# A hybrid decoder layer: attention by pairs of heads in plain fp32 with half tiles of fill, and the recurrence in compact 64x64 blocks

## What was changed

**Projection.** The unit of fill is a half tile: one k-tile, one half of the tokens, three matmuls. Of each quarter, first the four k-tiles of half 0, then of half 1 (in the last quarter the other way round). Half 0 goes to bank 0 or 1 by panel, half 1 always to bank 2; its panel_hi is due 28 half tiles into a panel (new semaphore s_p1). In attention wh and wl are four buffers deep and split three quarters ahead; in the recurrence two. No quarter is split at the start of a loop any more. Stores of a panel are issued while the loads of the panel two later go on. A `scale` of 1/8 goes into the emptying of the q panel.

**Attention.** 12 units a pair, each with both heads; 13 slots. Scores and output products are single plain fp32 calls per head, into two banks for scores and two halves of the partitions for the output; no splits of q, k, v or of the weights. rh and rl stay. Each ACT and DVE operation takes both heads. POOL loads q, k, v of the next pair near the end of this one.

**Recurrence.** The 128 x 128 matrices of a unit become two 64 x 64 blocks side by side in the partitions (128 x 64), each product two calls on 64 rows; all grams go before the masks. Elementwise work on them is half as wide. Every chunk has its own ark and arb calls. wt waits for both g. PE's loop is unrolled, and the seventh pair is peeled off on ACT and DVE.

The core of the diff:

```diff
-        UNITS = [(Q, e, b) for Q in range(2) for e in range(2) for b in range(4 * Q + 3, -1, -1)]
+        UNITS = [(Q, b) for Q in range(2) for b in range(4 * Q + 3, -1, -1)]
...
+        SB_DEPTH, RW_DEPTH = 4, 2
+        PRE_V, PRE, SLOTS, GROUP = 6, 12, NU + 1, 128
...
+        def half_tile(pe, p_, par, q, s, depth):
+
+            t, kk = (s // 4) ^ (q == 3), s % 4
+            k = q * QK + kk
+            if s == 0:
+                pe.wait_ge(s_wl, 4 * p_ + q + 1)
+            if k == 0 and t == 0:
                 need(pe, s_ulo, p_ - 1)
...
+            if k == 0 and t == 1:
+                need(pe, s_uhi, p_)
+            bank = banks[par] if t == 0 else banks[2]
+            for n, (wt, xt) in enumerate(((whs, xh), (whs, xl), (wls, xh))):
+                mm = pe.matmul(bank[:, :], wt[q % depth][:, kk], xt[:, k, t * HALF:(t + 1) * HALF],
...
+            return 64 * h + 2 * FILL[POINTS[k - 1]], 64 * h + 2 * FILL[point]
...
+        SPLITS = {4: {c: (c + 3, 4) for c in range(1, 17)},
+                  2: {c: (c + 1, 2) for c in range(1, 17)}}
...
+        def follow_dve(dve, p_, a, b, kind, scale=1.0):
+
+            for j in range(a + 1, b + 1):
+                if j % 32 == 28:
+                    panel_hi(dve, p_ + j // 32, (1 + j // 32) % 2, scale if j == 28 else 1.0)
...
```

Attention on PE:

```diff
...
-                        for m, (kt, qt) in enumerate(((kh, qh), (kh, ql), (kl, qh))):
-                            mm = pe.matmul(banks[4 + n % 3][:, lo[n]:], kt[h_, b * P:(b + 1) * P],
...
+                        for e in range(2):
+                            h_ = slice(e * HD, e * HD + HD)
+                            mm = pe.matmul(banks[3 + 2 * (n % 2) + e][:, lo[n]:], k_t[h_, b * P:(b + 1) * P],
+                                           q_t[h_, Q * HALF + lo[n]:(Q + 1) * HALF], start=True, stop=True)
                         mm.then_inc(s_z, 1)
...
-                        for m, (vt, at) in enumerate(((vth, pah), (vth, pal), (vtl, pah))):
...
+                        for e in range(2):
+                            h_ = slice(e * HD, e * HD + HD)
+                            mm = pe.matmul(banks[7][h_, lo[n]:], vt[:, b, h_], e_t[:, n % 2, e, lo[n]:],
+                                           start=first[n], stop=last[n], skip_group_check=True)
                         mm.then_inc(s_pv, 1)
```

The recurrence on PE (grams, a level, a chunk):

```diff
...
+                        for tl in range(2):
+                            for pp, tr in enumerate(chunk_rows):
+                                a = (2 * g + tl) * P + pp * CH
+                                for e in range(2):
+                                    h_ = slice(e * HD, e * HD + HD)
+                                    mm = pe.matmul(banks[4 + 2 * g + e][tr, m * P + tl * CH:m * P + (tl + 1) * CH],
+                                                   lhs[h_, a:a + CH], rhs[h_, a:a + CH], start=True, stop=True)
...
                             for u, _, _ in units:
-                                mm = pe.matmul(banks[4 + 2 * g][:, u * CH:(u + 1) * CH], nb[:, g, u], half_blocks(t_i[:, g, u], l, 0),
+                                for tr in chunk_rows:
+                                    mm = pe.matmul(banks[4 + 2 * g][tr, u * CH // 2:(u + 1) * CH // 2], nb[tr, g, u],
+                                                   half_blocks(t_i[tr, g, u], l, 0), start=True, stop=True)
...
-                        if pp == 0:
-                            for e in range(2):
...
+                        for e in range(2):
+                            pe.matmul(yt[e * HD:(e + 1) * HD, tl2:tl2 + CH], t2_tok[g][tr, 1, tl, e * HD:(e + 1) * HD],
+                                      ark[tr, g, tl + 2 * e], start=True, stop=False, skip_group_check=True)
...
-            with pe.Fori(0, NPAIR - 1) as i:
-                rw_pe(i, RW0 + 4 * i)
-            rw_pe(NPAIR - 1, None)
+            for i in range(NPAIR):
+                rw_pe(i, RW0 + 4 * i if i < NPAIR - 1 else None)
```

More of the change, by code:

```diff
@@ new lines, in sb_io @@
+                    pool.tensor_tensor(gt[:, 1], gt[:, 0], gt[:, 1], ALU.mult).then_inc(s_gp, 1)
+                    if Q == 1 and more:
+                        sb_load(i + 1)
+                    pool.wait_ge(s_y, 2 * i + Q + 2)
+                    pool.dma_start(mix_t[bass.ds(rows, P), Q * HALF:(Q + 1) * HALF], gt[:, 1]).then_inc(s_mst, 16)
+            for t in range(2):
+                pool.wait_ge(s_ust[t], 16 * 4)
+            sb_load(0)
+            sb_io(0, True)
+            with pool.Fori(1, NPAIR - 1) as i:
+                sb_io(i, True)
@@ L1366, in sb_pe @@
-                        mm.then_inc(s_z, 1)
-                    tiles(pe, p_, tiles_by(t - 1, 2), tiles_by(t, 0))
-                    n = t - 3
-                    if 0 <= n < NU:
-                        Q, e, b = UNITS[n]
-                        if first[n]:
-                            need(pe, s_y, 4 * i + chain[n])
-                        pe.wait_ge(s_al, U + n + 1)
-                        for m, (vt, at) in enumerate(((vth, pah), (vth, pal), (vtl, pah))):
-                            mm = pe.matmul(banks[7][:, lo[n]:], vt[:, b], at[:, n % 2, lo[n]:],
-                                           start=(first[n] and m == 0), stop=(last[n] and m == 2), skip_group_check=True)
-                        mm.then_inc(s_pv, 1)
@@ new lines, in sb_pe @@
+                        mm.then_inc(s_z, 1)
+                    tiles(pe, p_, tiles_by(t - 1, 1), tiles_by(t, 0), SB_DEPTH)
+                    n = t - 1
+                    if n >= 0:
+                        pe.wait_ge(s_rl, U + n + 1)
+                        for e in range(2):
+                            bank = banks[3 + 2 * (n % 2) + e]
+                            terms = [(c_r[:, 0], rh, n, lo[n]), (c_r[:, 0], rl, n, lo[n])]
+                            if not first[n]:
+                                terms += [(c_r[:, 1], rh, n - 1, lo2[n]), (c_r[:, 1], rl, n - 1, lo2[n])]
+                            if diag[n]:
+                                pe.matmul(bank[:, lo[n]:lo[n] + P], c_r[:, 3], c_r[:, 2], start=False, stop=False,
+                                          skip_group_check=True)
+                            for m, (ct, rt, j, a) in enumerate(terms):
+                                mm = pe.matmul(bank[:, a:], ct, rt[:, j % 2, e, a:], start=False, stop=(m == len(terms) - 1),
+                                               skip_group_check=True)
+                        mm.then_inc(s_arg, 1)
@@ L1434, in rw_pe @@
                     units = [(u, u % 2, u // 2) for u in range(4)]
+                    chunk_rows = [slice(CH * pp, CH * pp + CH) for pp in range(2)]
                     def cols(g, tl):
```

547 lines of the change are left out of this document (259 added, 288 removed).

## The computation

```python
xn = rms_norm(h, g_pre); u = xn @ w_in            # 2048 x 8320
u_shift = token_shift(u[..., :SHIFT_WIDTH], mu)    # r, k, v and two small ones
y_a = rwkv7_time_mix(u_shift, g_rwkv, ...)         # 16 heads of 64
y_b = stick_breaking_attention(q, k, v) * silu(g)  # 16 heads of 64
h = h + rms_norm(concat(y_a, y_b) @ w_out, g_post)
h = h + rms_norm(p @ w_ple, g_ple) * sigmoid(h @ w_plg)
```

## Where the time went without the edit

| | us |
|---|---|
| median of 3 runs | 4027.18 |
| lowest and highest | 4020.99, 4037.97 |
| the profiled execution: its span, first to last instruction | 4052.5 |
| busy in it: PE, DVE, ACT, POOL | 3707.0, 1952.6, 1470.6, 389.8 |

### One profiled run, no edit

The page is one execution under the profiler, slowest core; times in us unless marked ns, Lnnn a source line. Parts: engine busy times, 40 slices in busy tenths (PEclk is TensorE's granted clock), DMA queues, the critical chain, the costliest instruction groups (busy, mean ns, idle before and its releaser), DMA issues.

```text
span 4052.5 us, 52239 instructions
## 1 busy us (share of the span) xinstructions
PE 3707.0 (91%) x18161; PEld 2939.6 (73%) x18161; DVE 1952.6 (48%) x3416; ACT 1470.6 (36%) x2784; POOL 389.8 (10%) x491
## 2 busy tenths in 40 slices
PE   6999999999999799998989998999977898989997
PEld 5777777777777577777767777777755686878786
DVE  3264564565565544444545444455544325442444
ACT  4164464465455332222222222222222224333433
POOL 2000000000000011111111111111111000010001
PEclk9999999999999998898989988899975699999999
DMA  3212212212212211011111111111000233343322
GB/s 123 89 40 73 67 36 72 67 39 72 67 36 74 63 42 38 31 43 45 32 45 45 43 34 41 34 43 45 30 22 10 91 127 115 104 141 115 125 94 83
DMA packets 217289, 257.27 MB, mean 63 GB/s; under 512 B 12061, under 2 KB 146302, under 8 KB 214782
## 3 DMA queue, kind: packets, MB, share of 16 engines
q1 hardware_dynamic: 200878, 199.84, 15.4%
q0 software_dynamic: 16208, 54.68, 3.9%
HBM read 203.03 MB, written 51.45 MB: 63 GB/s over the span
## 4 chain that ended last, share of the span: by engine, by line
PE 78%; DVE 10%; issue 6%; ACT 4%; DMA 2%; DVEq 0%; POOL 0%; ACTq 0%; SPq 0%; POOLq 0%
PE ps L422 31%; PE ps L1563 17%; PE ps L1486 4%; PE ps L1493 4%; PE ps L1364 3%; PE ps L1390 3%; PE ps L1375 3%; ACT tt L775 2%; PE ps L1525 2%; PE ps L1519 1%; PE ps L1517 1%; PE ps L1526 1%; PE ps L1444 1%; PE ps L1505 1%; PE ps L1464 1%
## 5 line engine op out<-in xcount | busy, mean ns | idle before, releaser
L422 PE MATMUL ps<-xh,wh 128*128 128x512 f32 x2080 | 736.8, 437 | 32.9 <-DVE wl L400 32.9
L422 PE MATMUL ps<-xl,wh 128*128 128x512 f32 x2080 | 681.2, 410 | 0.0
L422 PE MATMUL ps<-xh,wl 128*128 128x512 f32 x2080 | 673.9, 406 | 0.0
L422 PEld LDWEIGHTS ps<-xh,wh 128*128 128x128 f32 x2080 | 384.6, 199 | 159.8 <-issue 66.7
L422 PEld LDWEIGHTS ps<-xl,wh 128*128 128x128 f32 x2080 | 414.7, 199 | 95.7
L422 PEld LDWEIGHTS ps<-xh,wl 128*128 128x128 f32 x2080 | 412.9, 199 | 95.5
L396 ACT ACTIVATE wh<-w_raw 128x512 fp32r<-128x512 f32 x260 | 162.1, 629 | 715.3 <-PE ps L422 711.1
L1244 DVE TENSOR_TENSOR vl<-v_raw,vh 128x1024 fp32r<-128x1024 f32 x136 | 166.6, 1225 | 434.3 <-ACT vh L900 434.1
L400 DVE TENSOR_TENSOR wl<-w_raw,wh 128x512 fp32r<-128x512 f32 x260 | 178.1, 690 | 387.0 <-ACT wh L396 374.1
L900 ACT ACTIVATE vh<-v_raw 128x1024 fp32r<-128x1024 f32 x136 | 144.2, 1060 | 467.1 <-PE ps L1563 466.7
L623 POOL TENSOR_TENSOR nb<-ld,m_r 128x512 f32<-128x512 f32 x160 | 217.2, 1370 | 831.5 <-DVE ld L1162 479.4
(11 more groups left out here) (237 smaller groups left out, 5436.2 us busy)
## 6 DMA issues: line engine op xcount, KB each, us to landing
w_raw<-in_w_in SPq DMA_DIRECT2D x260, 256.0 KB, 2.9
u_t<-u_stage SPq DMA_DIRECT2D x130, 256.0 KB, 2.1
v_raw<-in_w_out SPq DMA_DIRECT2D x64, 512.0 KB, 3.8
v_raw<-in_w_plg SPq DMA_DIRECT2D x64, 512.0 KB, 3.8
x_in<-in_x SPq DMA_DIRECT2D x8, 1024.0 KB, 10.8
m_in<-mix_t SPq DMA_DIRECT2D x16, 512.0 KB, 3.9
x_res<-in_x SPq DMA_DIRECT2D x8, 1024.0 KB, 4.9
layer_out<-rows POOLq DMA_DIRECT2D x32, 256.0 KB, 3.0
```

Of the source, the lines that this page charges most:

```text
L422: mm = pe.matmul(banks[2 * par + t][:, :], wt[:, q % 2, k % QK], xt[:, k, t * HALF:(t + 1) * HALF], start=(k == 0 and n == 0), stop=(k == ...
```

## A guess before measuring

PE, busy 91% of 4052.5 us, was taken as the bound, with the dependence chain in recurrence halves. 4052.5 - 118 (attention) - 230 (recurrence) + 3 (DMAs) = 3707.5, times 0.9938 = 3685 us; range 3575 to 3865.

## On the chip

Change in run time: -8.3%.

The changed kernel takes 0.9168 of the time of before, 95% interval 0.9141 to 0.9194. Its profiled execution lasts 3690.64 us, with a span of 3689.1 against 4052.5 before: 363 us less. Its four executions lie at 3690.64, 3690.96, 3757.66 and 3760.91; the upper two had a granted clock of 0.890 instead of 0.911 and are not in the ratio, but they are in the median of 3724.31. The forecast was 3685, the range 3575 to 3865.

What follows compares the result with a forecast made beforehand.

Steps and rivals of the forecast that it cites:

- Attention: Attention stage: 10.8 us a pair from overlapping plain fp32 calls plus 4 of waits, 118 us less, bounds 60 and 145.
- the recurrence with its last two halves: All recurrence halves: 246 us less from the steps, 16 taken off for the clock, 230 us less, bounds 0 and 300.
- POOL's DMAs between the stages: Between stages: POOL has two more DMAs, 3 us more.
- Start of pairs: Pair start in the recurrence: no idle PE or wait for wl, 5 us less in six even halves.
- Grams: Gram start to transposes in a half: all grams before narrower masks, 4 us less in odd halves, 6 in even.
- Levels: Inversion's ten steps in a half: row halves side by side with smaller loads, 19 us against 27, 8 less.
- State chain: State chain of a half: every chunk has ark and arb; extra ark in odd chunks costs 1.3 us more.
- Clock, 16 us: Recurrence: less PE activity leaves the clock low a little longer, 16 us taken off the gain.
- Rival B: Recurrence levels: row halves writing one PSUM bank do not overlap, steps stay 1.8 us; 3858 us, chance 0.22.
- Rival E: Recurrence: small blocks make PE look idle, clock stays at 1.2 GHz; slower, about 4170 us, chance 0.04.
- Rival C: Attention: the plain fp32 pairs do not overlap, 15.4 us a pair back; 3807 us, chance 0.06.
- Rival D: More gain: levels at 15 us, no clock lost, all attention waits gone; about 3590 us, chance 0.18.

Runs made afterwards that it cites:

- x_same_half: Changed kernel with attention scores of both heads of a pair computed from partitions 0 to 63; 3770.89 us, ratio 0.9361 to the kernel before.
- x_att: Changed kernel with the recurrence of before put back; attention by pairs, half tiles and PE's unrolled pair loop stay; 3867.82 us, ratio 0.9592 to the kernel before.
- x_lev_same: Changed kernel with both calls of each pair in the ten level steps on partitions 0 to 63; 4049.02 us, ratio 1.0033 to the kernel before.
- x_best: Changed kernel with ark behind R, one fill tile moved from behind the grams to before them, and fill spread evenly from last level to chain end; 3597.42 us.

## Review

### Why the prediction was right, and where it was not

The sum was 118 + 230 - 3 = 345 us, and the trace gives 363, so the middle of the range held. That it held so well is in part luck: attention gave some 41 us more than forecast, and the recurrence with its last two halves 207.8 us instead of 230, which is 22 less. Point by point:

- **Attention, forecast 118 us (60 to 145), measured 159.** The stage is 155.6 us shorter, although the wait for lw at its end grew by 3.5. So the term was too small by 41 and lies outside its bounds; by its own parts they reached only to 8 x (10.8 + 5) = 126. Of a pair's 20.2 us, 5.1 are waits (forecast 4) and 15.2 are PE's (forecast 10.8). The mechanism was right, and x_same_half confirms its price for scores (7.8 us a pair, 7.7 forecast). Taken from start to start over a pair, scores and output cost 33.2 us before, 3.1 of it waits, and 19.7 after: 10.4 less, so that difference held, while its two values (26 and 15.4) were each some 4 us too low, as changes of shape were left out on both sides. The mis-sized term is the rest of PE's time, which was called unchanged: the projection matmuls take 3.0 us less a pair, the suffix sums 1.5. The clock gives 1 to 2 of that (0.99 of 149.3 us is 3 us at the low level, of which half is lost); that the rest comes from fewer changes of shape is likely, but not shown.
- **POOL's DMAs between the stages, 3 us more.** The wait for lw before the first half is 21.8 us; it was 18.3.
- **Start of pairs, 30 us.** x_att shows 25, as a net. The rows named for it gave less than the 5 us a half that were taken: 2.06 of idle and 2.64 - 1.06 of later fill are 3.6, or 22 in six halves. The wait for wl at the start is no longer there (fill follows L1427 after 1.06 us, in odd halves and even ones).
- **Grams, 4 us in an odd half, 6 in an even one.** They gave more, 5.5 and 8.1: 7.6 us to the transposes instead of 13.1 and 15.7. All 64 calls are through after 2.0 us (forecast 1.8, bound 7.2).
- **Levels, 19 us instead of 27.** They take 18 to 21 us in eleven of the 14 halves with fill, and 25.5 in the other three. Their mean is 20.9 instead of 26.2, so 5.3 less and not 8. The working had 15 for a half at full clock (warm) and 26 for one at the low clock (cold), and both hold: the 19.5 us of the windows above have clock 0.82, so 7 us at the low level, and with the half of that taken off it is 16. What failed is that none of the 14 halves ran its levels warm throughout.
- **State chain, 1.3 us more.** 28.5 us in an odd half. Before it was 25.4 there and 29.4 in an even one; the chain of the kernel before in an odd and an even half, in windows:

```profile
1799.50:1824.90 25.40, 24.61 (x127) 16.43 (x127) 8.17 (x26) 3.17 (x6) 0.00 (x0) 0.93 0.00 1
1917.20:1946.60 29.40, 27.61 (x127) 18.51 (x127) 8.87 (x27) 3.65 (x7) 0.00 (x0) 0.83 0.03 9
```

  Against their mean of 27.4 it is 1.1 more, but a half at the low clock (0.70 in its chain) pays 34.5.
- **Clock, 16 us.** This was the term of the recurrence that failed in size. By the traces' record, low-clock time went from 308 to 386 us in the stage, and from 282 to 386 by the change of blocks alone (x_att). At half speed 104 us cost up to 52. The three even halves of 112.6 us alone are 3 x 13 = 40 us above the others. So the stage with fill gave 163.5 us, where the steps had 210 less 16. The two halves without fill gave 44 against 36.
- **Rival B** (no overlap in one bank, 3858 us) is refuted by the step of 1.04 us, against 1.89 when no overlap is possible. The Trainium skill, TensorEngine Tiling, Gotcha 1, says that different row tiles cannot access the same PSUM bank at once; here they write one bank at different partitions and run side by side, so the measurement differs from the rule and decides. B's PE time was right (1.8 us a step), but its total was far too low: x_lev_same stands at 4049, since B left the clock alone. Its second reason, that 32 columns gain nothing over 64, was not tested by itself. On one row half a record starts every 58 ns, where before it was 110 (16 in 1.76 us), but the weights shrank together with the columns.
- **Rival E** (slower, by the clock) had 0.04. Its mechanism is real: x_lev_same reaches a stage of 1756.8 us at clock 0.74 and ends 0.3% above before. To happen it needed B to be true as well.
- **Rival C** is refuted for scores. **Rival D** had no clock lost and levels at 15 us: x_best, at 3597, shows that its 3590 was within reach, though by other edits.

### What to carry to other kernels

Price PE's small plain fp32 products from start to start, pair the calls by row half so that they run side by side, and count changes of shape: an order of calls that keeps equal shapes together gave 27 us here for nothing. Then treat the clock as a term of the sum with its own bounds: in a stage PE was busy 97% and was granted 0.74. Put fill where PE waits (31 us here), and leave no long stretch without it (37 us in the chain); but look at the waits again afterwards, for fill spread over the levels brought new ones and gained nothing. Try places one tile at a time, as a tile moved by a few microseconds was worth 36 us.

### What the runs showed of the hardware that was not expected

- The granted clock does not follow PE's busy share over a stage: 0.98 at 95% busy in attention, 0.90 at 92% in the recurrence before, 0.87 at 95% after it, 0.74 at 97% when all level calls stood on one 64 x 64 quarter of the array, 0.93 at 96% in x_best. Part of the share is itself an effect of the clock, as the same work lasts longer at the low one.
- Calls on the two row halves of one PSUM bank overlap, even where four calls are issued on one half and then four on the other: 1.28 us a step, against 1.04 in alternation and 1.89 with no second half.
- Halves with the same instructions last 99 or 112.6 us in one execution, by clocks of 0.90 and 0.77, and the same recurrence lasts 1433.5 or 1457.0 us behind two versions of attention.
